# Hybrid decoder step: token pairs a partition in the cache pages, key scores on four column groups, and w_ada slabs set between the projections

## The edit

The w_ada slabs: each slab's four blocks of 512 columns go to partitions 0, 32, 64 and 96 of one PSUM bank; 12 slabs stand ahead of the projections and the other 12 follow, two after each half of the first three projections; the projections' order becomes Q_MB, K_MB, V_SB, V_MB, Q_SB, K_SB. The pages: each lands on 64 partitions with two neighbouring tokens each, two pages side by side. The key scores: each head pair p has its own column group, and the sum runs over the four sequences; chunks are counted as used once they are turned. The rows of the scores have another order, which the masks and copies follow.

```diff
-        for c in range(3):
-            for k in range(DT):
-                stream.append(("w", w_ada[:, k, c * SLOTW:(c + 1) * SLOTW]))
...
-        PROJ = [Q_MB, K_MB, Q_SB, K_SB, V_SB, V_MB]
-        for c in PROJ:
-            add_cols(w_in, BW * c)
+        PROJ = [Q_MB, K_MB, V_SB, V_MB, Q_SB, K_SB]
+        slabs = [(c, k) for c in range(3) for k in range(DT)]
+        AHEAD, BETWEEN = DT + DT // 2, 2
+        for c, k in slabs[:AHEAD]:
+            add_modulation(c, k)
...
+        for at, c in enumerate(PROJ):
+            for kh in range(2):
+                add_half(w_in, BW * c, kh)
...
+                n = AHEAD + BETWEEN * (2 * at + kh)
+                beside[at, kh] = slabs[n:n + BETWEEN]
+                for cc, k in beside[at, kh]:
+                    add_modulation(cc, k)
...
+        def page_room(n, j):
+
+            a = j % 2 * HD
+            return slot4(n)[a:a + HD, j // 2 * 2:j // 2 * 2 + 2, :]
+
+        def tokens_of(s):
+
+            first = s // 2 * 2 * P + s % 2
+            return slice(first, first + 2 * P - 1, 2)
...
-                        src = cache[0, bass.ds(page, 1)].rearrange("a p h d -> (a p) (h d)")
-                        sp.dma_start(slot4(n)[:, j, :], src).then_inc(landed[n % SLOTS], 16)
+                        src = cache[0, bass.ds(page, 1)].rearrange("a (p s) h d -> (a p) s (h d)", s=2)
+                        sp.dma_start(page_room(n, j), src).then_inc(landed[n % SLOTS], 16)
...
-                    act.activation(KT(tp // HALF % 8)[:, :, (tp % HALF) * P:(tp % HALF + 1) * P],
+                    act.activation(KT(tp // HALF % 8)[:, :, tokens_of(tp % HALF)],
...
-                act.activation(c3(AT[:, 0:PAGES, :].rearrange("p a b -> p (a b)"), 512), PS[:, 5:7, :], ACT.Copy)
...
+                for b in range(4):
+                    act.activation(AT[:, 0:PAGES, :].rearrange("x g (b p r) -> x g b p r", b=4, p=PAIRS)[:, :, b],
+                                   PS[:, 5:7, :].rearrange("x c (g p b r) -> x (c g) b p r", p=PAIRS, b=4, r=2 * NNEW)[:, :, b],
+                                   ACT.Copy)
...
-                    for q in range(4):
-                        last = mm(PS[0:9, 4 - 4 * (c % 2) + q, :], sT[:, k, :], slot4(n)[:, q, :], k == 0, k == DT - 1)
...
+                for q in range(4):
+                    last = mm(PS[32 * q:32 * q + 9, 3, :], sT[:, k, :], slot4(n)[:, q, :], k == 0, k == DT - 1)
+                last.then_inc(used, 1)
...
+                        if hh in (1, 2) and pg == 0 and p == 0:
+                            last.then_inc(used, 1)
                     last.then_inc(kt_fill, 1)
 
-            def pair_scores(gi, hh):
+            def row_scores(gi, hh):
                 g = gi % 2
+                hf, b = divmod(hh, 4)
                 for s in (kt_act, kt_dve):
-                    pe.wait_ge(s, 2 * (8 * gi + hh + 2))
+                    pe.wait_ge(s, 2 * (8 * gi + hh + 1))
                 for p in range(PAIRS):
-                    for q in (hh, hh + 1):
-                        hf, b = divmod(q, 4)
-                        last = mm(PS[32 * b:32 * b + 32, 2 + hf, :], QP[:, 4 * g + b, p, :], KT(q)[:, p, :], p == 0, p == PAIRS - 1)
-                        if p == PAIRS - 1:
-                            last.then_inc(used, 1)
+                    last = mm(PS[32 * p:32 * p + 32, 2 + hf, :], QP[:, 4 * g + b, p, :], KT(hh)[:, p, :], b == 0, b == 3)
+                    if hh < 6 and p == 0:
+                        last.then_inc(used, 1)
...
-                for hh in range(0, 8, 2):
+                for hh in range(8):
                     if hh < 6:
                         turn_keys(gi, hh + 2)
-                        turn_keys(gi, hh + 3)
-                    pair_scores(gi, hh)
+                    row_scores(gi, hh)
```

More of the change, by code:

```diff
@@ L111, in constants @@
     put("sin", np.sin(ang).transpose(1, 0, 2).reshape(P, -1))
-    b, t = i // (HEADS * NNEW), i % NNEW
+    b, t = i % (HEADS * NNEW) // (2 * NNEW), i % NNEW
     kb, kt = np.arange(NSM) // NNEW, np.arange(NSM) % NNEW
@@ L190, in build @@
         vn = [c3(carve(NT * BW), BW) for _ in range(2)]
+        oT_at = cursor[0]
         oT = [c3(carve(PAIRS * NTOK), NTOK) for _ in range(2)]
@@ L203, in build @@
         W_end = cursor[0]
-        mod_rows = c3(carve(2 * SLOTW, vn_at), SLOTW)
+        mod_rows = c3(carve(2 * 512, oT_at), 512)
         cursor[0] = W_end
@@ L356, in build, with add_modulation, add_half @@
         w_br = [t["w_br_sb"][0].rearrange("(k p) n -> p k n", p=P), t["w_br_mb"][0].rearrange("(k p) n -> p k n", p=P)]
-        stream = []
-        for c in range(3):
-            for k in range(DT):
-                stream.append(("w", w_ada[:, k, c * SLOTW:(c + 1) * SLOTW]))
+        stream, mod_chunk = [], {}
+        def add_modulation(c, k):
+            mod_chunk[c, k] = len(stream)
+            stream.append(("w", w_ada[:, k, c * SLOTW:(c + 1) * SLOTW]))
+        def add_half(w, col, kh):
+            stream.append(("w4", w[:, 4 * kh:4 * kh + 4, col:col + 512]))
         def add_cols(w, col):
             for kh in range(w.shape[1] // 4):
-                stream.append(("w4", w[:, 4 * kh:4 * kh + 4, col:col + 512]))
+                add_half(w, col, kh)
         Q_SB, K_SB, V_SB, Q_MB, K_MB, V_MB = range(6)
-        PROJ = [Q_MB, K_MB, Q_SB, K_SB, V_SB, V_MB]
-        for c in PROJ:
-            add_cols(w_in, BW * c)
+        PROJ = [Q_MB, K_MB, V_SB, V_MB, Q_SB, K_SB]
[3 more added lines that the diff above has]
+            add_modulation(c, k)
+        beside = {}
+        PROJ_END = []
+        for at, c in enumerate(PROJ):
+            for kh in range(2):
+                add_half(w_in, BW * c, kh)
+                if kh:
+                    PROJ_END.append(len(stream))
+                n = AHEAD + BETWEEN * (2 * at + kh)
+                beside[at, kh] = slabs[n:n + BETWEEN]
+                for cc, k in beside[at, kh]:
+                    add_modulation(cc, k)
+        MOD_END = [mod_chunk[c, DT - 1] + 1 for c in range(3)]
         page_chunk, GATE_END, BRANCH_END = {}, [], []
@@ L436, in await_chunk @@
                 eng.wait_ge(paged[n % SLOTS], lands[n][1])
-        MOD_END = [DT * (c + 1) for c in range(3)]
-        PROJ_END = [MOD_END[-1] + 2 * (c + 1) for c in range(6)]
         OUT_END = [BRANCH_END[-1] + 2 * (c + 1) for c in range(2)]
@@ L572, in load_pages @@
                     for j, page in enumerate(pages):
-                        src = cache[0, bass.ds(page, 1)].rearrange("a p h d -> (a p) (h d)")
-                        pool.dma_start(slot4(n)[:, HALF // 2 + j, :], src).then_inc(paged[n % SLOTS], 16)
+                        src = cache[0, bass.ds(page, 1)].rearrange("a (p s) h d -> (a p) s (h d)", s=2)
+                        pool.dma_start(page_room(n, HALF // 2 + j), src).then_inc(paged[n % SLOTS], 16)
             def mix_lows(a, b):
@@ L587, in pad_queries @@
             def pad_queries(r):
-                for p in range(PAIRS):
-                    for s in range(2):
-                        rows = slice(HD * s, HD * s + HD)
+                for s in range(2):
+                    rows = slice(HD * s, HD * s + HD)
+                    for b in range(4):
+                        at = 2 * NNEW * b + NNEW * s
                         ins = pool.tensor_copy(
-                            QP[rows, :, p, (2 * p + s) * NNEW:(2 * p + s + 1) * NNEW],
-                            qT[r][rows, p, NPR:NTOK].rearrange("p (b t) -> p b t", t=NNEW))
+                            QP[rows].rearrange("x (g b) a c -> x b g a c", b=4)[:, b, :, :, at:at + NNEW],
+                            qT[r][rows, :, NPR:NTOK].rearrange("x a (g b t) -> x b g a t", b=4, t=NNEW)[:, b])
                 ins.then_inc(qp_ready, 1)
@@ L724, in mix_highs, with copy_modulation @@
                     act.activation(mix_part(h)[0], raw_half(h), ACT.Copy).then_inc(mix_high, 1)
[L727 to L731, removed]
+            def copy_modulation(c):
                 act.wait_ge(used, MOD_END[c])
@@ L734, in _ @@
                     act.wait_ge(mod_fill, 1)
-                bank = 4 - 4 * (c % 2)
-                act.activation(c3(mod_rows[0:9, c % 2, :], 512), PS[0:9, bank:bank + 4, :], ACT.Copy).then_inc(mod_copy, 1)
+                act.activation(mod_rows[:, c % 2, :], PS[:, 3, :], ACT.Copy).then_inc(mod_copy, 1)
+            copy_modulation(0)
+            mix_highs(0, 2)
+            act.wait_ge(h_ready, 1)
+            act.activation(hP[0], hT[:, :, :], ACT.Copy).then_inc(hp_high, 1)
             def head_rstd(r):
@@ L755, in _ @@
                 last.then_inc(proj_free, 1)
+                if at in (0, 2):
+                    copy_modulation(1 + at // 2)
                 if at == 1:
@@ L835, in copy_weights @@
                     act.wait_ge(pt_fill, gi)
-                act.activation(c3(AT[:, 0:PAGES, :].rearrange("p a b -> p (a b)"), 512), PS[:, 5:7, :], ACT.Copy)
```

(75 more changed lines are left out.)

## What the kernel has to compute

```python
# sizes: D_MODEL 1024, SEQ 256, DEC_BATCH 8, DEC_SEQ 4, PAST_LEN 1024, PAGE_SIZE 128, 8 + 8 heads of 64, 32 experts
def adaln(c, w_ada, b_ada):                       # w_ada: 1024 x 6144 f32
    mod = jax.nn.silu(c) @ w_ada + b_ada
    return jnp.split(mod[:, None, :], N_MOD, axis=-1)

def decoder_layer(x, c, pos, attend, ...):
    sh1, sc1, ga1, sh2, sc2, ga2 = adaln(c, w_ada, b_ada)
    h = modulate(x, g_norm1, sh1, sc1)
    q_sb, k_sb, v_sb, q_mb, k_mb, v_mb, g_sb, g_mb = project_mixer_inputs(h, pos, w_in, q_norm_g, k_norm_g)
    o_sb, o_mb = attend(q_sb, k_sb, v_sb, q_mb, k_mb, v_mb)
    x = x + ga1 * merge_branches(o_sb, o_mb, g_sb, g_mb, w_br_sb, w_br_mb, w_out)
    h2 = modulate(x, g_norm2, sh2, sc2)
    ffn = moe_ffn(h2.reshape(b * t, dm), w_router, b_router, w_gu, b_gu, w_down, b_down)
    return x + ga2 * ffn.reshape(b, t, dm), (k_sb, v_sb, k_mb, v_mb)

def gather_pages(cache, layer, page_table):       # 8 pages of 128 tokens a sequence
    rows = cache[layer, page_table]
    db, n_p, ps, h, d = rows.shape
    return rows.reshape(db, n_p * ps, h, d)

def sb_sample(q, k_past, v_past, k_new, v_new):   # stick-breaking; MoBA has a block-sparse softmax instead
    z = jnp.concatenate([jnp.einsum('bthd,bshd->bhts', q, k_past),
                         jnp.einsum('bthd,bshd->bhts', q, k_new)], axis=-1)
    z = z.astype(jnp.float32) * ATTN_SCALE
    a = stick_breaking_weights(z, k_pos[None, :] < q_pos[:, None]).astype(v_past.dtype)
    return (jnp.einsum('bhts,bshd->bthd', a[..., :past], v_past)
            + jnp.einsum('bhts,bshd->bthd', a[..., past:], v_new))
```

## Where the time went without the edit

| | before |
|---|---|
| device time, median of 3 | 1843.49 us (1843.08 to 1843.88) |
| profiled execution, its span | 1841.95 us, 1840.3 us |
| TensorE busy | 1594.0 us (87%) |
| VectorE, ScalarE, GpSimd busy | 426.9, 303.5, 305.4 us |
| DMA moved | 546.90 MB, 297 GB/s mean |
| mean granted clock | 0.925 |
| w_ada stretch, projections | 19.34 to 110.93 us, 110.93 to 219.50 us |
| four key stages | 221.0 to 268.7, 279.1 to 322.6, 366.1 to 411.6, 456.5 to 497.6 us |
| gates, branches and output projection | 573.4 to 732.5 us |

### One profiled run, no edit

The page is one execution under the profiler, slowest core; times in us unless marked ns, Lnnn a source line. Parts: engine busy times, 40 slices in busy tenths (PEclk is TensorE's granted clock), DMA queues, the critical chain, the costliest instruction groups (busy, mean ns, idle before and its releaser), DMA issues.

```text
span 1840.3 us, 18997 instructions
## 1 busy us (share of the span) xinstructions
PE 1594.0 (87%) x6899; PEld 775.9 (42%) x6899; DVE 426.9 (23%) x771; ACT 303.5 (16%) x486; POOL 305.4 (17%) x289
## 2 busy tenths in 40 slices
PE   7997966766788974999999999998989999989973
PEld 2257644343437974443433433433424324324321
DVE  1227322324331226211111111211111112111016
ACT  1123322323233421001001000100100100101001
POOL 0045421312112741000001001000000000000003
PEclk9999977888989986999999999989999989999996
DMA  8854353737467444789999999999999999999983
GB/s 273 276 180 138 118 184 118 264 124 251 166 212 262 157 162 172 262 298 368 392 381 392 396 391 390 395 386 393 391 389 394 391 389 393 387 392 390 391 345 134
DMA packets 225825, 546.90 MB, mean 297 GB/s; under 512 B 15503, under 2 KB 15583, under 8 KB 222338
## 3 DMA queue, kind: packets, MB, share of 16 engines
q1 hardware_dynamic: 207392, 496.93, 73.7%
q0 software_dynamic: 17440, 45.73, 6.9%
q10 hardware_dynamic: 898, 3.01, 0.4%
HBM read 542.19 MB, written 15.47 MB: 303 GB/s over the span
## 4 chain that ended last, share of the span: by engine, by line
PE 67%; SPq 10%; DVE 9%; DMA 9%; issue 3%; ACT 2%; POOL 0%; ACTq 0%; POOLq 0%; DVEq 0%
PE PS L1480 60%; SPq L503 8%; DMA wide<-in_w_gu 5%; PE PS L1640 4%; SPq L506 1%; DMA ring<-in_cache_mb_k 1%; PE PS L1803 1%; DVE arena L1422 1%; DMA ring<-in_cache_sb_k 1%; DVE arena L1421 1%; DVE arena L1117 1%; DMA arena<-in_x_sample 1%; DVE arena L1116 0%; DMA ring<-in_w_in 0%; PE PS L1616 0%
## 5 line engine op out<-in xcount | busy, mean ns | idle before, releaser
L1480 PE MATMUL PS<-wide,arena 128*64 128x512 f32 (+1 forms) x3072 | 899.2, 618 | 35.9 <-DMA wide<-in_w_gu 33.9
L1480 PEld LDWEIGHTS PS<-wide,arena 128*64 128x64 f32 (+1 forms) x3072 | 327.6, 157 | 572.5 <-issue 568.4
L647 POOL DMA_INDIRECT choice_rows<-arena,rows_of x32 | 32.6, 1020 | 779.5 <-ACT arena L978 348.9
L580 POOL TENSOR_TENSOR WL<-ring,WL 128x1024 fp32r<-128x1024 f32 x48 | 117.4, 2457 | 179.6 <-ACT WL L724 179.5
L1640 PE MATMUL PS<-cst,ring 128*128 128x128 f32 x512 | 83.1, 338 | 60.5 <-issue 43.1
L1480 PE MATMUL PS<-WH,WL 128*128 128x288 f32 x768 | 107.9, 302 | 7.9 <-DVEq L1265 5.4
L1480 PEld LDWEIGHTS PS<-WH,WL 128*128 128x128 f32 x768 | 106.5, 194 | 11.7 <-DVEq L1265 5.7
L1640 PEld LDWEIGHTS PS<-cst,ring 128*128 128x128 f32 x512 | 78.6, 180 | 71.2 <-issue 60.4
L1480 PE MATMUL PS<-ring,small 128*9 128x512 f32 x192 | 82.9, 592 | 0.8 <-DVEq L1055 0.5
L1480 PE MATMUL PS<-WL,WH 128*128 128x512 f32 (+1 forms) x288 | 71.2, 410 | 10.2 <-POOL WL L580 10.2
L724 ACT ACTIVATE WL<-ring 128x1024 fp32r<-128x1024 f32 x56 | 58.6, 1056 | 123.8 <-PE PS L1480 79.2
(11 more groups left out here) (268 smaller groups left out, 1172.6 us busy)
## 6 DMA issues: line engine op xcount, KB each, us to landing
wide<-in_w_gu SPq DMA_DIRECT2D x256, 1024.0 KB, 14.9
wide<-in_w_down SPq DMA_DIRECT2D x128, 1024.0 KB, 15.3
ring<-in_w_ada SPq DMA_DIRECT2D x24, 1024.0 KB, 4.9
ring<-in_w_in SPq DMA_DIRECT2D x20, 1024.0 KB, 5.1
ring<-in_cache_sb_k SPq DMA_DIRECT2D x32, 256.0 KB, 3.5
ring<-in_cache_sb_k POOLq DMA_DIRECT2D x32, 256.0 KB, 4.3
ring<-in_cache_sb_v SPq DMA_DIRECT2D x32, 256.0 KB, 3.6
ring<-in_cache_sb_v POOLq DMA_DIRECT2D x32, 256.0 KB, 4.5
```

The source lines that it names most:

```text
L580: pool.tensor_tensor(low, raw_half(h), high.bitcast(F32), ALU.subtract).then_inc(mix_low, 1)
L647: pool.indirect_dma_start(Y4.rearrange("t (h n) -> (t h) n", h=n), bass.IndirectOffsetOnAxis(ap=rows_of[:, at, 0:1], axis=0), yb[:, 0:D // ...
L1480: return T.matmul(out, lhsT, rhs, start=start, stop=stop, skip_group_check=True)
```

## On the chip

Run time went down by 4.1%.

| | before | after |
|---|---|---|
| device time, median | 1843.46 us (1843.08 to 1843.88) | 1768.72 us (1763.55 to 1772.62) |
| ratio to before | | 0.9593 (95% interval 0.9568 to 0.9618) |
| profiled execution, its span | 1841.95 us, 1840.3 us | 1763.55 us, 1761.9 us |
| TensorE busy | 1594.0 us (87%) | 1505.6 us (85%) |
| mean granted clock | 0.925 | 0.927 |

A forecast was written before the change was run, and what follows sets the result against it. Ahead of the experts, TensorE and the loads were taken to alternate, the experts' long stretch of loads staying untouched. 1843.5 - 54 (first part) - 42 (key stages) + 5 (costs) = 1752 us, 8 times in 10 between 1727 and 1786.

The forecast's parts named there:

- The larger page packets I count as nothing: Cache page loads: the larger packets of the new page layout were given no cost or gain in the sum.
- the way to a slower kernel: Page chunks: half-speed loads on 64 partitions, column groups not overlapping, over 5 us a chunk, about 1860 us; chance slower 0.04.
- Key stages, 42 us saved forecast: Four key stages: early release refills the ring under the turns; a stage falls from 43.5 to about 33 us.
- turns at 2.7 us a chunk: Key stages: turning a key chunk was claimed to stay at 2.7 us after the change.
- scores at about 1 us: Key stages: scoring a chunk on four column groups was claimed to fall from 1.8 to about 1 us.
- First part, 54 us saved forecast: Slabs and projections: 12 slabs ahead at load pace, 12 beside three projections; six projections end near 165 instead of 219.5 us.
- The rope of the keys now ends under later projections: First part: the keys' rope was claimed to finish while later projections run; no separate size given.
- The 5 us of strided copies: Costs: weights copied in four strided pieces, 1 us more four times, plus evacuations writing every second word; together perhaps 5 us.

## Afterwards

### Why the prediction was right in size, and which step failed

The prediction was 1752 us, in a range of 1727 to 1786 us; 1768.72 us was measured. It saw both places where the time would come from, and put at nothing the cost that keeps the gain below what the change could give. That the total came within 17 us is partly luck: with the pages on 128 partitions the same kernel took 1721.4 us, under the whole range.

**The main cause.** The changed kernel is faster because the slabs of w_ada no longer hold the projections back (39.7 us by the traces) and because the key stages are shorter (52.2 us by the traces), in good part because key pages give their slots back once turned: with the release alone put back behind the scores, the kernel took 1794.9 us, 26 to 30 us more. The scores on four column groups, 1.0 us a chunk instead of 1.8 us, are worth about 26 us over 32 chunks by an estimate from these two times; no run takes them by themselves. It is not faster by more because its pages land on 64 partitions: with that undone alone it took 1721.4 us, 44 to 47 us less; with 2 KB packets on the same 64 partitions it took 1772.8 us, so the partitions matter and not the packets. In the kernel before, that layout alone cost 66 us (1907.2 us).

**"The larger page packets I count as nothing": this step failed.** It looked at the size of packets and not at the partitions, and took half-speed loads only for the way to a slower kernel. The loads did become slower (a DMA share of 1.02 at 245 GB/s in a key stage, against 1.00 at 353 GB/s with 128 partitions, so about 0.7 of the rate and not half), yet the kernel stayed faster, because the new release lets them run nearly without pause. The term was 0 in the sum and measured 44 to 47 us.

**Key stages, 42 us saved forecast, 52.2 us measured.** Counted from their first turn to their last scores, the four took 174.6 us before and 122.4 us after. A stage was forecast at 33 us, with turns at 2.7 us a chunk and scores at about 1 us; with the change one took 26.9 to 32.7 us, and on 128 partitions 22.4 us. The turns were the mis-sized term. The 2.7 us are not in the stretch that the forecast reads, where two chunks took 6.5 us; they fit the pair after it (5.3 us). With the change a chunk takes 1.9 us. The granted clock of that stretch was 0.55, near the lower level of 1.2 GHz, right after TensorE had stood for 5.5 us while a load came in. The window and the timeline of before:

```profile
241.43:247.95 6.52, 6.52 (x34) 6.35 (x36) 2.07 (x3) 2.19 (x4) 0.00 (x0) 0.55 0.28 109
...
241.43 6.52 PE L1640 MATMUL PS<-cst,ring 128*128 128x128 f32 x32 [5.45 <-issue]
```

As many turns took 3.7 us at 226.2 us, at a clock of 1.00, so the wait had cost about 2.8 us beyond its own length. After the change TensorE's pauses in this part of the second stage are 1.8 and 2.4 us, and the 16 turns of a chunk behind each take 1.94 us:

```profile
235.80:253.20 17.40, 12.93 (x140) 7.75 (x137) 5.54 (x8) 4.97 (x8) 4.92 (x10) 1.00 1.03 255
```

Scores came as forecast: the 8 instructions of a chunk take 1.0 us instead of 1.8 us.

**Value stages, not in the sum.** The stretches between the key stages took 105.4 us with the change and 98.8 us before, 6.6 us given back. In the two value stages among them TensorE stood 5.3 and 5.4 us for value pages, before 1.9 and 3.3 us. From the last scores to the first expert the changed kernel took 241.1 us, the one before 234.9 us: another 6.2 us. With pages on 128 partitions this stretch took 229.6 us. Up to the split of the last gate's weights alone it was 94.3 us against 72.3 us, but 10 to 12 of these 22.0 us are work of TensorE that now stands ahead of that split: a block of 48 gate products and the last 16 value products. TensorE's waits for value pages in it, total, times and longest, before and then after:

```profile
PE PS L1480 <- DMA ring<-in_cache_mb_v: 2.8, 3, 1.2
...
PE PS L1514 <- DMA ring<-in_cache_mb_v: 8.5, 4, 3.5
```

And the work that moved: behind the split before (569.9 us), ahead of it after (506.6 us):

```profile
573.41 8.17 PE L1480 MATMUL PS<-WH,WL 128*128 128x288 f32 x48 [2.13 <-ACT arena L875]
581.51 3.63 PE L1480 MATMUL PS<-ring,arena 128*32 128x512 f32 x16
...
496.91 6.66 PE L1514 MATMUL PS<-WH,WL 128*128 128x288 f32 x48 [0.45 <-ACT arena L909]
504.21 3.63 PE L1514 MATMUL PS<-ring,arena 128*32 128x512 f32 x16 [0.64 <-DMA ring<-in_cache_mb_v]
```

**First part, 54 us saved forecast, 39.7 us measured.** The slabs took about 1.0 us of TensorE each, where under 1 us was forecast, and the three projections with slabs between took 24.7, 22.4 and 22.5 us, where 22 us each was forecast. Two waits were left out. The first projection started at 55.8 us and not at 50, since ScalarE splits the first w_in half ahead of the activations, and so both splits and VectorE's remainder follow the load's landing, as the chain of waits shows:

```profile
40.27 7.28 DMA ring<-in_w_in
47.57 2.00 ACT WL L752 x2
49.57 2.02 ACT WH L764
51.61 4.18 DVE WH L1116
```

And TensorE stood 8.6 us ahead of the fifth projection, because that one waits for the last modulation, which VectorE does only after the rope of the keys. The timelines of VectorE and of TensorE show it:

```profile
150.88 0.31 DVE L1087 TENSOR_TENSOR modT<-PS,small 128x144 f32<-128x144 f32 x1
```

```profile
142.20 0.60 PE L1556 MATMUL PS<-cst,arena 128*128 128x128 f32 x4
151.35 1.06 PE L1514 MATMUL PS<-WH,WL 128*128 128x288 f32 x3 [8.56 <-issue]
```

The end came 14.8 us later than the 165 us forecast. 3.5 us of that are a slip in adding up: a start at 50 us, three projections of 22 us and three of 17.5 us make 168.5 us. (The 50 us are rounded too: 12 slabs of 2.8 us from 19.3 us on end at 52.9 us.) The late start added 5.8 us, the three projections with slabs 3.6 us, the gap ahead of the fifth projection 8.9 us, with the turn of the last modulation in it, and the last copy out 1.2 us. The fifth and sixth together took 27.2 us and not 35 us, which gave 7.8 us back, and the fourth 0.5 us. "The rope of the keys now ends under later projections" was wrong by the gap: the fifth began only behind it. With all slabs put ahead the kernel took 1784.6 us, 16 to 18 us more, so setting them between the projections has a share of its own, beside the four column groups that cut the slabs' TensorE time from 82.9 to 24.9 us.

**The sum.** 54 + 42 - 5 = 91 us were forecast; 74.7 us came by the medians and 78.4 us by the traces. By the traces the first part gave 14.3 us less than forecast and the key stages 10.2 us more. The value stages and what follows them, left out of the sum, gave 12.8 us back, and the experts 0.7 us. The 5 us of strided copies lie inside these stretches and were too much for the weights: the four pieces took 1.21 us where one copy took 1.02 us, so 0.2 us more each time and not 1 us.

### What to carry to other kernels

When a load's shape changes, read the DMA share beside GB/s: a share near 1 at a rate that another stretch of the same kernel beats means that the loads themselves have become slow, and the number of partitions they land on is the first thing to vary, before the packet size. A buffer should be given back when its last reader is done, not when the result is: this paid 26 to 30 us here even with slower loads. And the length of a load in the chain of waits is not what the engine lost to it, nor is a place in the chain the same amount of work in both kernels: read the engine's own idle time beside it. A wait moved behind an engine's other work (the modulation behind the rope) has to be priced by that engine's queue, not by its own 0.3 us.

### What the runs showed of the hardware

- Pages of 256 KB onto 64 partitions: 218 to 222 GB/s on the plateau of the kernel before with that layout, mostly 210 to 260 GB/s in the denser key stages with either packet size, though each queue's two pages go to different halves. The same pages onto 128 partitions: 353 GB/s at a share of 1.00.
- Four fp32 matmuls on four column groups ran side by side: 8 instructions of 512 columns in 1.0 us, where two groups gave 16 in 3.6 us.
- TensorE's granted clock was 0.55 in turns that followed 5.5 us of standing while a load came in: 32 of them took 6.5 us, against 3.7 us at a clock of 1.00 at 226.2 us, ahead of the first wait. With the change, after pauses of 1.8 and 2.4 us, the clock was 1.00 and 16 turns took 1.94 us.
